# Moving cache loads, one store, one row scaling and one modulation between slots of a hybrid decoder kernel

**Trace summary.** The page is one execution under the profiler, slowest core; times in us unless marked ns, Lnnn a source line. Parts: engine busy times, 40 slices in busy tenths (PEclk is TensorE's granted clock), DMA queues, the critical chain, the costliest instruction groups (busy, mean ns, idle before and its releaser), DMA issues.

```text
span 672.5 us, 14104 instructions; the slowest of 8 cores (664.5 to 672.5 us)
## 1 busy us (share of the span) xinstructions
PE 600.3 (89%) x4180; PEld 304.5 (45%) x4180; DVE 513.5 (76%) x1428; ACT 340.7 (51%) x559; POOL 348.8 (52%) x228
## 2 busy tenths in 40 slices
PE   0049999999999997999999799999999999999981
PEld 0024455445454553555554345454545555555540
DVE  1011888589978978999977589876977897789997
ACT  0023267366556742455585447575555664455540
POOL 4010351256576665556666056654655565466774
PEclk9999999999999998999999899999999999999996
DMA  8999999882583349236547955832553322222232
GB/s 133 210 187 175 210 196 223 185 255 80 137 247 101 118 113 102 68 92 211 183 112 255 316 153 124 227 96 88 171 143 101 87 87 88 87 87 87 80 87 110
DMA packets 68546, 97.68 MB, mean 145 GB/s; under 512 B 44056, under 2 KB 50392, under 8 KB 66040
## 3 DMA queue, kind: packets, MB, share of 16 engines
q1 hardware_dynamic: 61480, 81.58, 43.4%
q0 software_dynamic: 6992, 15.21, 14.9%
HBM read 79.99 MB, written 24.38 MB: 155 GB/s over the span
## 4 chain that ended last, share of the span: by engine, by line
PE 77%; DMA 9%; DVE 6%; issue 3%; POOL 2%; ACT 2%; POOLq 0%; DVEq 0%; another core or an unknown queue 0%; SPq 0%; ACTq 0%
PE ps L365 37%; PE ps L431 14%; PE ps L386 10%; DMA wsb_q<-w_q 6%; PE ps L408 4%; PE ps L464 3%; PE ps L416 2%; PE ps L497 1%; DVE Eb L1236 1%; DMA srs<-sld 1%; PE ps L500 1%; PE ps L454 1%; DMA xT_s<-srT 1%; PE ps L677 1%; PE ps L696 1%
## 5 line engine op out<-in xcount | busy, mean ns | idle before, releaser
L431 PE MATMUL ps<-wog,mixT 128*128 128x512 bf16 x512 | 115.7, 379 | 1.1 <-DMA mixT<-mixed 1.1
L1483 POOL TENSOR_TENSOR ot<-ot,lnb_bc 128x1024 f32<-128x1024 f32 x30 | 70.9, 2364 | 42.3 <-DVE ot L1191 40.3
L1499 POOL TENSOR_TENSOR scr<-scr,smalls_s 128x4 f32<-128x4 f32 x33 | 33.8, 1024 | 102.3 <-DVE scr L1158 88.4
L1505 POOL TENSOR_TENSOR qkr<-rA,rB 128x1024 bf16<-128x1024 f32 x29 | 74.2, 2557 | 16.1 <-DVE rB L1137 11.4
L431 PEld LDWEIGHTS ps<-wog,mixT 128*128 128x128 bf16 x512 | 49.9, 98 | 61.0 <-issue 1.2
L1478 POOL TENSOR_TENSOR ot<-ot,lnw_bc 128x1024 f32<-128x1024 f32 x30 | 70.9, 2362 | 1.9 <-ACT ot L888 1.9
L1493 POOL TENSOR_TENSOR scr<-scr,smalls_s 128x1 f32<-128x1 f32 x33 | 28.4, 861 | 77.2 <-DVE scr L1207 77.2
L386 PE MATMUL ps<-hT,wsb_q 128*128 128x512 bf16 x224 | 56.4, 401 | 2.0 <-DMA wsb_q<-w_q 2.0
L365 PE MATMUL ps<-wsb_vr,hT 128*128 128x512 bf16 x232 | 56.3, 387 | 0.8 <-DVE Sst L1317 0.8
L365 PE MATMUL ps<-wsb_qr,hT 128*128 128x512 bf16 x232 | 55.1, 380 | 0.0
L365 PE MATMUL ps<-wsb_kr,hT 128*128 128x512 bf16 x232 | 54.8, 379 | 0.0
(11 more groups left out here) (205 smaller groups left out, 1201.7 us busy)
## 6 DMA issues: line engine op xcount, KB each, us to landing
xT_s<-xT SPq DMA_DIRECT2D x8, 2048.0 KB, 12.1
xt<-xp SPq DMA_DIRECT2D x32, 512.0 KB, 4.7
yp<-ot SPq DMA_DIRECT2D x29, 512.0 KB, 3.1
tabt<-tabs SPq DMA_DIRECT2D x29, 128.0 KB, 4.4
wog<-wada POOLq DMA_DIRECT2D x3, 1024.0 KB, 24.8
sld<-wada POOLq DMA_DIRECT2D x2, 1024.0 KB, 43.3
sld<-srT SPq DMA_DIRECT2D x8, 256.0 KB, 4.7
xT_s<-srT SPq DMA_DIRECT2D x8, 256.0 KB, 6.5
```

Source lines behind the costliest of these rows:

```text
L431: ins = e.matmul(bank(bk + nh), mixT[:, u % 2, kc, :], wog[:, kc, nh * 512:(nh + 1) * 512], start=kc == 0, stop=kc == 7)
L1483: e.tensor_tensor(o, o, lnb_bc[:], ALU.add).then_inc(p_yout, 1)
L1499: e.tensor_tensor(rstd, vpe, smalls[:, 16:20], ALU.pow).then_inc(p_rstd, 1)
L1505: e.tensor_tensor(qkr(u).rearrange("p h d -> p (h d)"), rA[:], rB[:], ALU.add).then_inc(p_qk, 1)
```

**Starting point.**

| what | value |
|---|---|
| time, median of 3 | 675.54 us (675.06 to 693.96) |
| time of the profiled execution | 674.07 us |
| its span on the slowest core | 672.5 us |
| spans of the eight cores | 664.5 to 672.5 us |
| TensorE busy with matmuls | 600.3 us (89%) |
| VectorE, ScalarE, GpSimd busy | 513.5, 340.7, 348.8 us |
| share of TensorE in the chain that ended last | 77% |
| 239.4 to 260.0 us (slots 9 and 10): TensorE busy, clock | 16.99 of 20.6 us, 0.97 |
| 260.0 to 266.0 us: TensorE busy, clock | 6.00 of 6.0 us, 0.81 |
| 340.0 to 384.0 us (sample slot): TensorE busy, DMA share | 39.28 of 44.0 us, 0.75 |
| start of an output projection to the next, slots 5 to 6 | 182.11 to 200.78 us |
| the same, slots 9 to 10 | 251.76 to 275.93 us |

**Task.**

```python
h = x * (1.0 + scale[:, None, :]) + shift[:, None, :]
z = h @ w_in                       # q_a, k_a, v_a, g_a, q_r, k_r, v_r, g_r
o_a = sink_attention(q_a, k_a, v_a, sinks)        # window 128
s = jnp.einsum('bihd,bjhd->bhij', qf, kf) * dmat[None]
intra = jnp.einsum('bhij,bjhe->bihe', s, vf)
inter = jnp.einsum('bihd,bhde->bihe', qf, Sf) * q_decay
S_new = exp(log_gamma * L) * Sf + jnp.einsum('bjhd,bjhe->bhde', kf * k_decay, vf)
mixed = jnp.concatenate([o_a * silu(g_a), groupnorm(o_r) * gn_w * silu(g_r)], axis=-1)
y = mixed @ w_out
x = layernorm(ALPHA * x + gate[:, None, :] * y) * ln_w + ln_b
```

**Patch.** Four things move; no arithmetic is added or left out. First, the four loads of cached values leave slot 9 and are issued two in slot 10 and two in slot 11; the memset and the load of keys stay in slot 9. Second, in the sample slot the store of tile 14's rows moves behind the ten first state stores and the last state reload, and GpSimd waits for `v_Ecc` (the limit that VectorE puts on the exponentials of the cached scores) before it adds the two rotated halves of the next tile. Third, the row scaling of tile 1 on ScalarE moves from in front of slot 4's exponential to behind it, and GpSimd does `affine_bias(0)` before `row_rstd(1)`. Fourth, three of the eight modulations of group 6 move from slot 18 to slot 17, where they wait for the load of `xT`.

```diff
--- before.py
+++ after.py
@@ -255,7 +255,7 @@
         TSLOT[FIRST[g] - 2] = [(g, 2), (g, 3)]
         TSLOT[FIRST[g] - 1] = [(g, 4)]
     TORDER = [(0, c) for c in range(5)] + [(1, c) for c in range(5)] + [gc for u in sorted(TSLOT) for gc in TSLOT[u]]
-    HSLOT = {0: [(1, 0, 2), (1, 2, 4), (1, 4, 6), (1, 6, 8)], 4: [(2, 0, 4)], 5: [(2, 4, 8)], 7: [(3, 0, 4)], 8: [(3, 4, 8)], 15: [(5, 0, 5), (5, 5, 8)], 18: [(6, 0, 5), (6, 5, 8)],
+    HSLOT = {0: [(1, 0, 2), (1, 2, 4), (1, 4, 6), (1, 6, 8)], 4: [(2, 0, 4)], 5: [(2, 4, 8)], 7: [(3, 0, 4)], 8: [(3, 4, 8)], 15: [(5, 0, 5), (5, 5, 8)], 17: [(6, 0, 3)], 18: [(6, 3, 8)],
              20: [(7, 0, 4)], 21: [(7, 4, 8)], 24: [(8, 0, 4)], 25: [(8, 4, 8)]}
     OLD = {u: j for j, u in enumerate((5, 6, 9, 10, 18, 19, 22, 23))}
     S_PARTS = [(0, 3), (3, 6), (6, 8)]
@@ -997,7 +997,6 @@
             evacuate_qkrT(u + 1)
             tanh_gates(u + 1)
             evacuate_va(u + 1)
-            scale_out(1)
 
         for u in range(U + 2):
             live = u < U
@@ -1011,6 +1010,8 @@
                 n = UNITS[u][1]
                 e.wait_ge(t_Sc, prompts(u))
                 e.activation(out=Eb[:, 0, :], in_=banks(4), func=AF.Exp, scale=0.125).then_inc(a_Ec, 1)
+                if u == EARLY:
+                    scale_out(1)
                 if u == EARLY + 1:
                     modulate(*HSLOT[u][0])
                 if EARLY < u < U - 1:
@@ -1556,9 +1557,9 @@
                 rotate_add(u + 1)
                 row_rstd(0)
                 decay_keys(u + 1)
-                row_rstd(1)
                 e.wait_ge(v_lnr, EARLY - 2)
                 affine_bias(0)
+                row_rstd(1)
             elif u in (EARLY, EARLY + 1):
                 group_rstd(u)
                 weigh_rows(u - 3)
@@ -1585,6 +1586,7 @@
             elif u == SM:
                 spread_values()
                 affine_bias(u - 2)
+                e.wait_ge(v_Ecc, 1)
                 rotate_add(u + 1)
                 row_rstd(u - 1)
                 group_rstd(u)
@@ -1606,8 +1608,9 @@
                     e.wait_ge(d_mt[k], turned(EARLY - 2 + k))
                 e.memset(va1c[:, :, :, 64:65], 2.0).then_inc(p_ones, 1)
                 e.dma_start(out=kTc, in_=ckT).then_inc(d_kc, 16)
+            if u in (10, 11):
                 e.wait_ge(p_ones, 2)
-                for j in range(4):
+                for j in range(2 * u - 20, 2 * u - 18):
                     e.dma_start(out=va1c[:, 4 * j:4 * j + 4, :, 0:64],
                                 in_=cvN[:, 4 * j:4 * j + 4, :].rearrange("k s (h d) -> k s h d", h=2)).then_inc(d_vc, 16)
 
@@ -1725,7 +1728,7 @@
                                 in_=ot[:, (U - 1) % 2, nh * 512:(nh + 1) * 512]).then_inc(d_y[(U - 1) % 2], 16)
             elif u == EARLY:
                 store_y(0)
-            elif u == SM or u >= U - 1:
+            elif u >= U - 1:
                 store_y(u - 2)
             if live and u != SM and u < U - 1:
                 turn_mixed(u)
@@ -1746,6 +1749,7 @@
                     if 2 <= it < 2 + 16 - NSL:
                         load_state(it - 2 + NSL)
                     if it == 2 + 16 - NSL:
+                        store_y(u - 2)
                         load_x(u + 1)
                     if it >= 3 + 16 - NSL:
                         load_sample_gate(it - 3 - 16 + NSL)
```

**Effect.** Run time went down by 1.1%.

The changed kernel takes 667.52 us (median of 4 runs, 666.71 to 668.93), the kernel before 675.37 us. The ratio is 0.9885, with a 95% interval of 0.9867 to 0.9904, so the change is worth 7.8 us. The slowest core's span falls from 672.5 to 666.0 us between the two profiled executions.

A forecast was written before the change was run, and what follows sets the result against it. TensorE, with 77% of the chain of waits, was taken to bound every slot touched. Terms of 4.7 + 2.5 + 0.9 - 0.4 = 7.7 us took 675.5 to 667.8 us, range 663.5 to 673.5 us.

The forecast's parts named there:

- the moved value loads: Slot 9: without the four load issues, TensorE's 3.61 us wait and 1.1 us of lower clock go; 4.7 us gained.
- the sample slot: Row store no longer blocks the queue, stores and reloads start about 2 us sooner; 2.5 of 4.0 us of waits gained.
- slot 4: The exponential starts some 1.3 us sooner, which removes a 0.77 us wait; 0.9 us gained with a small wait behind it.
- group 6: Slot 17: ScalarE stalls for a load landing about 9.7 us after issue, its copy comes 1 us late; 0.4 us lost.
- a lock between VectorE and GpSimd: Slot 9: VectorE's limit takes 4.75 us, elsewhere about 0.7, because VectorE is shut out while GpSimd computes.
- the clock: After TensorE's wait in slot 9, the clock is 0.81 for the next 6 us, which loses another 1.1 us.
- The step that placed the collision: Put the value loads' issue, GpSimd's late row products and TensorE's 3.61 us wait all in slot 9.
- The moved loads fit: Slots 10 and 11: two loads cost about 1.8 us, within the 2 to 3 us for which GpSimd otherwise idles.
- The rival: Loads in slots 10 and 11 each repeat the 3.6 us wait, late `xT` costs 3 us: 677.6 us; no separate chance.

**Why the prediction was right, and where it was off.**

The forecast was 667.8 us and the kernel takes 667.5 us, 7.8 us less than before. It was the sum of four terms: 4.7 us for the moved value loads, 2.5 us for the sample slot, 0.9 us for slot 4, and a loss of 0.4 us for group 6. All four had the right sign. By the slots of the two profiled executions, as means of eight cores, they came to 5.1, 1.6 and 1.4 us and a loss of 0.5 us. So two sizes were off by a third to a half, in opposite directions, and the place of the main one was wrong by a slot; that the sum came within 0.3 us is in part luck.

**The main cause is a lock between VectorE and GpSimd, and it was read rightly.** The kernel is faster above all because VectorE's limit in slot 10 no longer waits out two products of GpSimd, for which TensorE stood still: that is 5.1 of the 7.3 us by which the eight cores, as their mean, come sooner to their last gate activation. VectorE limits the exponentials of the attention scores with an operation that reads two bf16 tiles from SBUF. In the kernel before, on all eight cores, this limit took 4.75 us in slot 10 in place of 0.68 us, and it ended 0.55 us after GpSimd's second product. The two products, and TensorE's first projection matmuls behind its wait, from the timeline of the kernel before:

```profile
253.63 2.36 POOL L1478 TENSOR_TENSOR ot<-ot,lnw_bc 128x1024 f32<-128x1024 f32 x1
255.95 2.33 POOL L1505 TENSOR_TENSOR qkr<-rA,rB 128x1024 bf16<-128x1024 f32 x1
...
259.84 3.09 PE L386 MATMUL ps<-hT,wsb_q 128*128 128x512 bf16 x8
```

The second product starts without a gap after the first, and ends at 258.28 us; the limit ended at 258.84 us, and TensorE waited 3.61 us for it. The four loads (3.53 us of GpSimd's time) made the first product late, and so the second could follow at once, since what it waits for on VectorE was long there. With the four loads moved alone, the kernel took 671.05 us beside 676.29 us, 5.6 us less by the ratio, and slot 10 fell from 23.8 to 18.7 us. With the loads left in place and GpSimd made to wait for the limit between the two products, the limit took 2.46 us; with that wait ahead of both, 0.68 us, and slot 10 took 20.7 and 19.0 us. That shows the cause without the loads being touched, and that their traffic is not it. The fixed distance says the same: around slots 4, 10 and 16 of all eight profiled kernels, on all their cores, 107 limits took over 0.9 us, and every one ended 0.54 to 0.57 us after a product of GpSimd; in the kernel before the one in the sample slot took 2.40 us and ended at 364.04 us, the product at 363.49 us. The Trainium skill, in the page "SBUF — State Buffer", section "Who interferes with whom", says that "A DVE instruction with two SBUF inputs contends with a GpSimd instruction that reads SBUF", as one exclusive lock; both products and the limit are of these kinds, and the 4.75, 2.46 and 0.68 us agree. The Trainium skill says there too that DMA does not contend with a compute engine, with which the 0.68 us beside a DMA share of 1.10 agree.

**The size of that term was 4.7 us, and it measured 5.1 us as the mean of the cores.** The missing part is the clock, for which 1.1 us had been charged. After its wait TensorE ran at the lower of its two levels, 1.2 in place of 2.4 GHz, for a while: on the slowest core of the kernel before the clock was 0.50 from 259 to 261 us, and the first eight projection matmuls took 3.09 us, where eight take 1.89 us otherwise. Cores 3 and 5 had the same wait of 3.6 us but a granted clock of 1.00 right behind it, and their slot 10 took 22.4 us; the other six took 24.0 to 25.0 us, most of them 24.1 us. So the lock costs 3.7 us, and the clock behind it mostly 1.7 us where it falls (1.6 to 2.6 us). The Trainium skill, in the page "TensorE: Matmul & The Clock Gate", section "What's actually happening", says that "the default state is throttled, and activity releases the throttle", with which this fall after a standstill agrees; why two cores were spared is not shown.

**The step that placed the collision was wrong by one slot.** The prediction spoke of slot 9, and of slots 10 and 11 for the moved loads. GpSimd issues the loads at the end of its slot, so what they delay is the next one: slot 10 before, slots 11 and 12 after. The sum did not depend on it, but with all loads left in place and GpSimd's wait for the limit put into slot 9 nothing was gained (676.48 us against 676.29 us, and 0.6 us more in slot 9).

**The moved loads fit, as forecast, but only just.** Two of them take GpSimd 1.88 us and leave it 0.38 us idle. The limit of the next slot meets the tail of a product and gets through in the 0.15 us before the following one, in 0.75 us. The rival, in which each of the two slots that the moved loads reach repeats the 3.6 us wait, did not come about: they took 18.7 and 15.5 us before and after.

**The sample slot was charged 2.5 us, and fell by 1.6 us between the two profiled executions.** The mechanism holds: with the row store behind the state reloads the first state store leaves right after its state, and TensorE's waits in that slot fell from 4.1 to about 2.7 us as the mean of the cores. Two profiled kernels with the store behind took 39.7 us there; five with the sample slot as it was took 41.3, 42.0, 42.1, 42.4 and 43.0 us, which makes about 2.5 us. But a part of that is the clock, which scatters from core to core and from one execution to the next: with the value loads moved alone, core 5 had a clock of 0.76 there and took 45.3 us, core 7 had 1.00 and took 39.4 us. Among cores with a clock of 1.00 the slot took 39.7 us with the store in front (nine cores) and 38.2 us with it behind (seven); at 0.95 to 0.97 it was 42.4 and 40.4 us, at 0.91 it was 42.9 and 41.4 us. So the edit itself is worth 1.4 to 2.0 us, and the 2.5 us were too much; whether it also helps the clock is not shown. With the store back in front and GpSimd's wait for the limit kept, the slot took 43.4 us at a mean clock of 0.85, and at equal clock, on the few cores that allow it, 42.0 us (one core at 0.95) and 43.3 us (two at 0.91): most of the gain is the store's and not the wait's.

**Slot 4 was charged 0.9 us and gave 1.4 us.** The exponential started 1.4 us sooner, and TensorE's two waits behind it, 0.8 and 0.4 us, both went. The gain hangs on a load: GpSimd now does the affine step of tile 0, which waits for the normalization's bias, ahead of tile 1's reciprocal root. Where that load was late, on one core of the twenty-four profiled with this edit, the slot took 16.9 us, as much as without it.

**The term for group 6 had the right sign but the wrong reason for its size.** The prediction charged 0.4 us on every core, for a copy 1 us late, and saw no gain in moving the three modulations; it took the 9.7 us from issue to landing of one core for all. In fact that load took 8.1 to 11.1 us after the change, and the cores fell apart: slots 17 to 19 gained 0.6 to 0.8 us on the five cores where it took 8.1 to 9.0 us, and lost 0.9, 3.2 and 3.8 us on cores 2, 1 and 7, where it took 10.7, 10.4 and 11.1 us and ScalarE stood 4.5, 5.1 and 6.1 us for it, with the copy that TensorE needs queued behind. That is a loss of 0.5 us as the mean. Three of the five that gained stood 2.5 to 2.9 us, which did them no harm. Cores 1 and 7 lost most because their load was also issued later, 2.5 and 2.8 us into slot 17 where the others issued it at 1.6 us: they had the shortest sample slots, 37.9 us, and SyncE was still waiting there for its last state stores to land. So a part of what those two gained in the sample slot was given back. But a short sample slot is not all of it: core 6, with 38.4 us, lost nothing, and with the row store back in front of the state stores core 1, with 42.3 us, lost 1.0 us at a load of 10.8 us. Why the load takes 8 us on one core and 11 on another is not shown. With group 6 taken back the ratio to the kernel before was 0.9874 in place of 0.9885, which is not told apart.

**What to carry to other kernels.**

A VectorE operation that takes several times its usual span has been waiting inside it: compare its end with the end of what GpSimd ran beside it, and if the distance is fixed (here 0.55 us), move or order the GpSimd work and not the operation. Issuing a DMA from GpSimd costs the time of the issue, and it is paid by whatever that engine does next, perhaps in the next slot; spread the issues so that each fits the idle time behind it. When a stage gets shorter, look at what the next stage takes from memory: a load may now be issued late in it. And size such a load by its spread over the cores (here 8.1 to 11.1 us), not by the time of one.

**What the runs showed that was not expected.**

A VectorE operation that waits for GpSimd does not get its turn between two GpSimd operations that follow without a gap (255.95 us against 255.99 us in the kernel before), so it waited out both, 4.75 us; a gap of 0.15 us was enough to let it in. The clash goes the other way too: where both products were put behind the limit, the row product took 3.34 us in place of 2.36 us, beside VectorE's residual addition, which has two inputs in SBUF. And the same wait of 3.6 us cost six cores their clock and left it to two, so that one cause weighed 3.7 us on two cores and 5.3 to 6.3 us on six. The time of the sample slot goes with its granted clock: the same code took 39.4 us on a core at 1.00 and 45.3 us on one at 0.76.
